# Adding the quarters of a norm's sum with one bf16 product of a rounded and a remaining part

### What does this kernel compute?

```python
def rmsnorm(x, g):
    y = x * lax.rsqrt(jnp.mean(x * x, axis=-1, keepdims=True) + EPS)
    return y * g

def sublayer(x, fn, mod_k, g_pre, g_post, res_weight):
    shift, scale, gate = mod_k[:, 0, None, :], mod_k[:, 1, None, :], mod_k[:, 2, None, :]
    h = rmsnorm(x, g_pre) * (1.0 + scale) + shift
    y = rmsnorm(fn(h), g_post)
    return x + res_weight * gate * y

def swiglu(h, w_in, w_out):            # D_MODEL 1024, hidden 2816
    a, b = jnp.split(h @ w_in, 2, axis=-1)
    return (jax.nn.silu(a) * b) @ w_out

# the state space's inputs, inside s5_mixer
    bu = jnp.einsum('gpn,bsgn->bsgp', b_bar, ug)
```

### What was edited?

The three parts of the change: the quarters are added in bf16, the state space's inputs are handed to the plan in runs of eight products (one bank) and no longer one by one, and the plans of all five engines are new. Of the quarters, each is summed in 32 equal partitions. ScalarE now writes the bank rounded to bf16, and a new VectorE strand `l` writes in bf16: in the lower 16 partitions of each 32 the bank minus its rounded value, in the upper 16 the bank itself (rounded on the way). The product with `ones` (1/1024) then gives 16 times the sum of both, divided by 1024, and the scale 64 in the logarithm's activation makes it the mean. One wait is added ahead of a reload of `x` on SyncE.

```diff
-                w.wait_ge(an, ("parts", s, p, nn))
-                w.wait_ge(vm, "thirty-second")
-                e.matmul(PS(6 + nn), thirty_second, pre_r(nn), start=True, stop=True).then_inc(*pre_sum((s, p, nn, 7)))
+                w.wait_ge(vn, ("parts", s, p, nn))
+                e.matmul(PS(6 + nn), ones, both_parts(nn), start=True, stop=True).then_inc(*pre_sum((s, p, nn, 7)))
...
                             if im and g2:
                                 i.then_inc(*small_mm(("sp", p, blk, pp)))
-                            yield
+                    if pp % 2:
+                        yield
...
-                    e.activation(out=pre_r(nn), in_=PS(6 + nn), func=AF.Copy).then_inc(*an(("parts", s, p, nn)))
+                    e.activation(out=high_part(nn), in_=PS(6 + nn), func=AF.Copy).then_inc(*an(("parts", s, p, nn)))
                     yield
                 w.wait_ge(pre_sum, (s, p, nn, 7))
-                e.activation(out=pre_r(nn), in_=PS(6 + nn), func=AF.Ln, bias=EPS).then_inc(*an(("ln", s, p, nn)))
+                e.activation(out=pre_r(nn), in_=PS(6 + nn), func=AF.Ln, scale=64.0 if (s, p) in QUARTERED else 1.0, bias=EPS).then_inc(*an(("ln", s, p, nn)))
...
+            def low_parts():
+                for s, p in PRES:
+                    for nn in range(2 if (s, p) in QUARTERED else 0):
+                        w.wait_ge(an, ("parts", s, p, nn))
+                        w.wait_ge(l_small, "small")
+                        e.scalar_tensor_tensor(out=both_parts(nn), in0=high_part(nn), scalar=CST.f(o_low, [[1, 1]]), in1=PS(6 + nn), op0=ALU.mult, op1=ALU.add).then_inc(*vn(("parts", s, p, nn)))
+                        yield
...
                 for k in range(8):
                     w.wait_ge(q_act, ("sq", 4, 0, 0, k))
+                    w.wait_ge(vs, ("carry", 3, 1))
                     yield from reload(1, k)
```

The plans differ throughout; the first words of TensorE's show how:

```diff
-d n16 d78 s4 d4 s20 d7 s d2 s d s17 d s5 d7 s4 d4 s4 n2 s16 d6 s4 d2 s2 d s2 d7 s16 d2 s d s d s d s2 d2 s3 d s16
+n4 d n12 d69 s2 d2 s d s2 d5 s3 d3 s3 d s13 d7 s4 d s4 d6 s16 d2 s2 d4 s d s d n s d s d s2 d3 s16 d8 s5 n d s2
```

More of the change, by code:

```diff
@@ L37 @@
 GATED = [(0, j) for j in range(8)] + [(1, j) for j in (1, 2, 3, 4, 5, 6, 7, 0)]
-SMALL = 144 + 48 + 48 + 16 + 4 + 4 + 4
+SMALL = 144 + 48 + 48 + 16 + 4 + 4 + 4 + 4
 LAST = ((0, 512, 4), (512, 256, 5), (768, 128, 6), (896, 128, 7))
@@ L104 @@
     "pe": """
[L105 to L112, removed]
@@ L113 @@
-d40 p d11 p d24 p2
+n4 d n12 d69 s2 d2 s d s2 d5 s3 d3 s3 d s13 d7 s4 d s4 d6 s16 d2 s2 d4 s d s d n s d s d s2 d3 s16 d8 s5 n d s2 d s17 d7 s2 d s d s2 d2 s d s d s d
+s16 d10 s d2 s d2 s5 d s17 d10 s3 d3 s3 d s d2 s d s16 d10 s4 d2 s2 d3 s d s d s16 d4 n d4 n d99 p d8 p d4 p d12 p d12 n2 d6 n d32 n2 d4 n d106 x d x
+d x5 d3 x d2 x2 s d x4 d2 x3 d7 x d5 x d x d4 x3 d2 x d x2 d8 x2 d10 x2 d2 x2 d2 x2 s d x d2 x s d3 x d2 x d s x d x d2 s d x d x s d2 s4 d x s3 d s d
+x2 d x d2 x s d7 x s d2 s3 d s2 d s d s2 d7 p d3 p s5 p d s2 d s2 d2 s d s d p s2 d4 s4 d18 p n2 p d p d2 n d2 p d3 p d2 p d p5 n p d n p2 n d5 p d3 p
@@ new lines @@
+d22 n2 d4 n d10 n2 d2 n d10 s d8 s d7 s4 d s4 d8 s d2 s3 d2 s3 d2 s d2 s d2 s d8 s d6 s d4 s d2 s3 d s4 d16 s d2 s3 d2 s4 d3 s d s d33 p d p2 d10 p
+d20 n2 d5 n d39 n2 d2 n d102 p d7 p d p d2 p d27 n2 d8 n d25 n2 d2 n d197 p d9 p2 d2 p d39 n2 d5 n d30 n2 d24 n d164 p d7 p2 d7 p d18 n2 d9 n d19 n2
+d2 n d65 s2 d3 s d2 s d11 s d3 s d5 s2 d6 s2 d15 s3 d5 s d15 s2 d s2 d4 s2 d13 s2 d12 s2 d6 s d10 s d s2 d26 s d9 s d23 s2 d10 p d4 p2 d5 p d10 p d n2
+d4 n p d6 p2 d4 p d2 p d3 p d2 n2 d2 n d5 p2 d9 p d p d3 p d4 p d6 p d p d2 p d8 n2 d2 n d16 n d n d2 n d14 s2 d11 s d2 s3 d14 s2 d s d s d2 s2 d16 s
@@ L114 @@
+d s3 d10 s d3 s d7 s2 d10 s d s d8 s2 d2 s d2 s d11 s2 d2 s d20 s d2 s d3 s d130 p3 d4 p d11 n d n d3 n d2 n d n d3 n2 d2 n d4 n d n d n d2 n2 d2 n d2
+n d2 n d20 p2 d2 p d42 p d176 p d18 p d39 p d p d44 p d4 p d41 p2
 """,
     "act": """
-s n5 s2 n s n s n4 e3 n3 e n23 e12 s2 e2 s e s6 e2 n3 s n s e n s4 n3 s e n e n s6 n2 e2 n s3 e s4 e s e s e s3 e s2 e2 s3 e s5 e3 s5 e s2 n e3 s n s4
-n e n2 e2 n e2 n3 e n4 e n6 e5 n4 e12 n e n e n e n e n5 e n3 e n3 e n2 e n2 e2 n e n2 e2 n5 e n3 e n2 e n2 e n4 e n4 e25 x10 s x2 s2 x s4 x e s4 e
@@ L118 @@
[L118 to L125, removed]
+s n2 s n2 s3 n e2 n7 e n4 e n21 e8 s e4 s2 e2 s5 n s n2 e s e s2 n2 e n e s2 n s e s e s e n s3 n e s2 n e s e s5 e s2 e s2 e s e s n s2 n e2 s2 n s e
@@ new lines @@
+s2 n s n e s e2 s n2 e s2 e s4 n e2 s3 e s e s e s e2 n4 e n3 e n4 e2 n e n e3 n2 e n e2 n e3 n e4 n2 e3 n3 e n3 e n3 e n4 e n2 e3 n e n3 e3 n e n e n
+e n6 e n2 e n2 e n e n3 e n2 e4 n e4 n e13 x6 e x e x s2 e s4 x s3 e x s11 x s8 x s5 e x s e2 x e x3 s x e2 s2 x s2 x2 e x e x s e s x e3 s n3 e3 n e3
+n2 q n4 q n e2 n e q n3 q e2 n3 e q n e2 q2 e q2 n q3 n2 q n q n e q2 n13 e4 n7 e4 n3 e n2 e n3 e2 n2 e n e2 n2 e n4 e n e2 n e n s2 n e s n s e s e n
+s n2 e n9 e2 s6 n s6 n s3 e s2 e s13 e3 s e2 s e2 s e3 s e5 s2 e34 n e n e4 n3 e n4 e n4 e n2 e2 n3 e n e7 n3 e n2 e n2 e n e n e n2 e n5 e n2 e4 n e
@@ new lines @@
+n e n e5 n e2 n e2 n2 e n e n2 e n e2 n2 e n3 e n e n3 e n2 e2 n e2 n2 e2 n4 e n4 e2 n8 e n e n2 e n2 e n e38 n3 e2 n3 e5 n2 e n e n3 e n3 e n3 e6 n6
+e7 n2 e3 n e n e6 n3 e3 n2 e n e6 n e2 n e n4 e3 n e7 n e n e n e3 n5 e2 n5 e n e n2 e2 n2 e n e n e n4 e n e n5 e2 n3 e n10 e28 s3 e2 s e5 s2 e6 s2
+e2 s2 e4 s e3 s e5 s3 e2 s e2 n4 e n e n3 q n e n3 q e n3 q e n2 q e n q2 n e2 n q n3 e n q2 n e2 n4 e q2 n e n q n3 e q n4 e n4 q e n2 q n2 q n2 e n
+e n e n2 e n5 e3 n2 e n4 e n2 e n2 e2 n2 e n e2 n2 e n4 e n e n4 e n e n2 e3 s e s e3 s e3 s e3 s2 e4 s2 e3 s e2 s2 e4 s e5 s e3 s e4 s e s e9 q e3 q2
@@ L126 @@
+e q e q3 e2 q2 e q e3 q e q3 e2 q2 n6 e n2 e n e n2 e n12 e n e2 n2 e n11 e n e n2 e2 n2 e13 n2 e39 n e n e11 n2 e3 n2 e7 n2
 """,
     "dve": """
-s2 m s66 m n4 m n m5 n s m9 n m5 n g10 s10 g s6 g s3 m s3 g s3 g s7 g s4 g s2 g s6 g s8 g s3 m s3 g s4 g2 s7 g s5 m s g s6 g s3 m g s2 g s3 g s2 m s3
-g s4 m s3 g s3 g s2 g m s3 g s5 m g s2 m s g s3 g m g s2 g n2 m g n4 g n g n2 g m n4 g2 n3 m g m g2 m g2 m g2 m g m g2 m g m g3 m g2 m g2 n5 g n2 m n2
-g n4 g n4 g n3 g n m n g n6 g n3 g n2 g m n4 g n m n2 g m g n5 g n3 g m g3 m g2 m g4 m g12 m g5 m g2 s m2 s25 m s17 m s4 m s2 m g2 m g2 m g4 s17 m s4
@@ L131 @@
[L131 to L138, removed]
@@ L139 @@
-g2 s4 g s17 g s8 g s10 g s5 g s7 g s11 g s5 g s4 g s14 g s5 g s2 g s6 g s11 g s8 g2 s7 g s8 g s4 g s13 g s6 g s4 g s9 g s9 g s5 g36 n4 g n2 g n7 g n2
-g n8 g n2 g n7 g2 n16 g3 n g n g n2 g n4 g n2 g4 n2 g n3 g4 n2 g n7 g3 n8 g38 n3 g n2 g n3 g n3 g n g n2 g n g n g n g n2 g n g n g n g n2 g2 n g n g
-n g n g2 n4
+s15 m s27 m2 s2 m s6 m s2 n s m2 s4 m s m n2 s3 n m s n m2 s m3 n s2 m s m2 s n m2 n s m2 s g6 s2 g s2 g s8 g s3 g s m s2 g2 s5 g s6 g s7 g s2 g s5 g
+s3 m s g2 s4 g s3 g s4 g s7 g s6 g s2 m s g s g s6 m g s7 g s2 g s g s m g s7 g s3 g m s3 g s3 g s m s2 g s5 m s2 g m g s2 m s g2 m s n4 g2 m n g2 n3
@@ new lines @@
+m n g n2 g m n g3 m n2 g m g2 m2 n g3 m g m g m n g3 n g m g n2 g n9 g n3 g2 n2 m n3 l n g n g n m n g n2 g n6 g n m n2 g n g2 n m n g n2 l g3 n2 m g
+n3 g m g2 m g n g2 m n g3 m n g6 m g m g4 m g m2 g2 s g s g s4 m s11 g s2 m s2 g s27 m g m g2 s g m g2 s5 m s12 g s3 g m s9 m s2 g s8 g s m s8 g m s g
+s9 g s m g s4 n s n s2 n s n17 m n l n19 l m n4 m s2 n2 s2 n s2 n m2 s9 n s n2 s n2 s n2 s2 n2 s n s n s n2 s n2 s n2 s n2 s n2 s2 n l n s2 n2 s n2 s
+n s n s n2 s2 n2 s n s n l n3 s n13 s3 g2 n s2 g m g s g s2 g s10 g2 s g s g s9 g m s2 g s2 g m g2 s7 g s2 g s4 g s2 g s4 g m s g s g n3 g n g n2 m n
@@ new lines @@
+g n4 m n g2 n7 g m n2 g2 l m n g2 m n4 g n4 m n g n g n g m g n3 g m n3 g n l g2 n3 g2 m2 g m2 g n g m g2 n m2 g2 n g m g3 n g m2 g2 n m g3 n m g n g
+n3 g m2 n g n2 m g n3 g n4 m n2 g n2 g n2 g n l g n3 g n m n g n9 g m n g2 n3 l g m n2 g n g2 m g n2 m n3 g s g s4 m s4 g2 s5 m s2 g s2 m s14 g s7 g s
+m g s5 g s11 g s12 g s2 g s2 g s3 g s10 g s2 g s2 m g s3 g s5 m s g s6 g s3 m s g s4 g s5 g s m s4 g s3 m s3 g s7 g s5 g s m s2 g s3 m s g s2 g m s5
+g2 s m2 g3 m g m g m g4 n4 m n g n m n m g n3 g n3 g n2 g2 n4 g n g2 l g n3 m n4 g n2 g n2 m g n5 m g2 n3 m g2 n m g l g2 m g m g3 n g m g3 m n g n g2
@@ new lines @@
+m n2 g m g3 m g n g m g2 m2 g2 n m g m g2 m g m g m g2 m g2 m2 g4 m g m g n g2 m n g n2 g n m n2 g n3 g n6 g n g n3 g n m g n l n g m n2 g n s n4 g n3
+g n8 g2 l n3 g2 n2 g m n2 g n m g m g4 s5 g s11 g s g s10 g s2 m g s13 g s3 g s5 m s2 g s g s10 g s3 g s9 g s3 g2 s2 g s g s9 g s4 g s12 g s5 g s4 g
+s3 g s16 g s2 g s2 g s g s g s g s10 g2 s g s6 g2 s4 g s4 g4 n9 g n3 g n4 g n5 g l s n2 s g n6 g n4 g n6 g n g l g2 n5 g2 n6 g n5 g2 n13 l n19 l n7 g
+n g3 s16 g s7 g s2 g s6 g s11 g s5 g s4 g s10 g s g s8 g s2 g s9 g s7 g s8 g s8 g s5 g s3 g s3 g s4 g s4 g s15 g s g s13 g s g s7 g s6 g2 s5 g s8 g s
@@ L142 @@
+g s g s3 g31 n11 g n6 g2 n8 g n8 g n5 g n2 g n5 g n g n2 g2 n2 g n3 g3 n g n g n4 g4 n2 g n g3 n2 g n8 g n g n g n3 g3 n g4 n2 g29 n3 g3 n5 g3 n2 g n
```

(27 more changed lines are left out.)

### What does the profiler show before the change?

How to read it: one execution, slowest core, us unless ns; L and a number is a source line. 1 busy time by engine, 2 the same in 40 slices (tenths; PEclk the granted TensorE clock), 3 DMA queues, 4 the chain that set the end, 5 groups by cost and what they waited for, 6 DMA issues and landing times.

```text
span 2328.9 us, 34324 instructions; the slowest of 8 cores (2322.3 to 2328.9 us)
## 1 busy us (share of the span) xinstructions
PE 2249.8 (97%) x11543; PEld 1035.1 (44%) x11543; DVE 1305.0 (56%) x2336; ACT 950.1 (41%) x1516; POOL 376.5 (16%) x507
## 2 busy tenths in 40 slices
PE   2999999999899999999999999999999999999998
PEld 1444444444344444444444444444444444444447
DVE  6686373338766542778374337295376871284215
ACT  4345164253872741641154117433286451353112
POOL 2111301022000304000400030001300001330112
PEclk8999999999999999999999999999999999999999
DMA  8888768766644667668766677986769866458732
GB/s 255 187 169 172 155 129 186 135 119 135 147 69 85 132 128 137 126 140 184 157 132 130 138 146 156 190 197 135 131 140 218 178 156 108 71 83 180 152 60 85
DMA packets 148044, 333.82 MB, mean 143 GB/s; under 512 B 53665, under 2 KB 62241, under 8 KB 147874
## 3 DMA queue, kind: packets, MB, share of 16 engines
q0 software_dynamic: 50544, 162.19, 44.5%
q1 hardware_dynamic: 97330, 169.43, 23.4%
HBM read 454.35 MB, written 40.40 MB: 212 GB/s over the span
## 4 chain that ended last, share of the span: by engine, by line
PE 87%; DVE 6%; issue 3%; ACT 2%; DMA 2%; DVEq 0%; SPq 0%; ACTq 0%; POOLq 0%
PE ps L472 47%; PE ps L515 21%; PE ps L535 3%; PE ps L667 2%; PE ps L721 2%; PE ps L651 2%; PE ps L585 1%; PE ps L597 1%; DVE xT_sb L1542 1%; PE ps L705 1%; PE ps L841 1%; DVE Yreg L1572 1%; PE ps L573 1%; DMA ring<-ada_r 1%; PE ps L558 1%
## 5 line engine op out<-in xcount | busy, mean ns | idle before, releaser
L472 PE MATMUL ps<-HA,ring 128*128 128x512 bf16 x2752 | 603.8, 379 | 0.7 <-DVE sqt L1472 0.4
L472 PE MATMUL ps<-HB,ring 128*128 128x512 bf16 x2720 | 598.1, 380 | 5.1 <-DMA ring<-win_r 2.3
L515 PE MATMUL ps<-Ureg,ring 128*128 128x512 bf16 x2464 | 540.5, 379 | 0.0
L1458 DVE TENSOR_TENSOR Ureg<-ps,Ureg 128x512 bf16<-128x512 f32 x352 | 240.6, 686 | 412.0 <-PE ps L472 346.6
L1054 ACT ACTIVATE Ureg<-ps 128x512 bf16<-128x512 f32 x352 | 208.0, 595 | 557.7 <-PE ps L472 555.3
L472 PEld LDWEIGHTS ps<-HB,ring 128*128 128x128 bf16 x2720 | 264.2, 98 | 326.2 <-issue 16.0
L472 PEld LDWEIGHTS ps<-HA,ring 128*128 128x128 bf16 x2752 | 266.3, 98 | 320.8 <-issue 7.7
L515 PEld LDWEIGHTS ps<-Ureg,ring 128*128 128x128 bf16 x2464 | 240.6, 98 | 288.8 <-issue 0.5
L2123 POOL DMA_DIRECT2D ring<-win_r x176 | 94.2, 535 | 1059.1 <-PE ps L472 856.1
L1079 ACT ACTIVATE Yreg<-ps 128x512 f32<-128x512 f32 x112 | 66.7, 596 | 406.2 <-PE ps L515 406.2
L1651 DVE SCALAR_TENSOR_TENSOR ring<-ring,cond 128x1024 f32<-128x1024 f32 x128 | 162.7, 1271 | 97.4 <-DMA ring<-ada_r 97.4
(11 more groups left out here) (243 smaller groups left out, 1946.6 us busy)
## 6 DMA issues: line engine op xcount, KB each, us to landing
ring<-win_r POOLq DMA_DIRECT2D x176, 512.0 KB, 6.7
ring<-ada_r SPq DMA_DIRECT2D x128, 512.0 KB, 4.7
ring<-wout_r POOLq DMA_DIRECT2D x112, 352.0 KB, 5.3
Xs_scr<-xT_sb SPq DMA_DIRECT2D x24, 512.0 KB, 8.7
xT_sb<-Xs_scr SPq DMA_DIRECT2D x24, 512.0 KB, 8.6
xT_sb<-x_r SPq DMA_DIRECT2D x16, 512.0 KB, 11.7
xT_sb<-Rd_scr SPq DMA_DIRECT2D x16, 512.0 KB, 6.8
ring<-glu_r POOLq DMA_DIRECT2D x14, 512.0 KB, 6.2
```

The costliest lines, as they stand in the source:

```text
L472: i = e.matmul(PS(bank), rb(("win", s, p, m), k * 256 + which * 128), h_at(s, p, k, nn * 512), start=(k == 0), stop=(k == 7))
L515: i = e.matmul(PS(bank), rb(key, kk * 128), u_at(m, nn), start=(m == 0), stop=(m == NM - 1))
L1458: e.tensor_tensor(out=u_at(m, nn), in0=PS(bank), in1=u_at(m, nn), op=ALU.mult).then_inc(*gt(("gate", s, p, m, nn)))
```

### What were the times without the change?

| what | before |
|---|---|
| time, median of 3 runs | 2334.59 us |
| time, fastest run | 2333.0 us |
| span of the profiled execution, slowest core | 2328.9 us |
| spans of the 8 cores | 2322.3 to 2328.9 us |
| TensorE, products (PE) | 2249.8 us busy, 97% |
| VectorE (DVE) | 1305.0 us, 56% |
| ScalarE (ACT) | 950.1 us, 41% |
| GpSimd (POOL) | 376.5 us, 16% |
| mean granted TensorE clock, by core | 0.992 to 0.993 |
| chain that ended last | PE 87%, DVE 6%, issue 3%, ACT 2%, DMA 2% |

### Did it help?

Change in run time: +2.4%.

The changed kernel took 2380.2, 2395.7 and 2399.2 us (2399.22 us is the median of all five executions) against 2335.2 us of the kernel before in the same job; the ratio is 1.0239, 95% interval 1.0196 to 1.0281.

The account below looks back on a forecast made before the run. The prediction took TensorE, busy 2249.8 of 2328.9 us, to set the pace. From 2334.6 us it took 11.4 (bf16 products), 1 (inputs in runs of eight) and 1 (new turns), giving 2321 us, range 2311 to 2331 us.

Parts of the forecast that it names:

- The step that failed: New order of turns: shifts gaps of the opening and waits around the mixers a few us either way; 1 us gain counted.
- The prediction's reason: Both layers between the opening and last output: TensorE almost without a gap, busy 2249.8 of 2328.9 us.
- The gain: Product adding the four quarters: one bf16 product instead of float32 gives back 0.63 us, 18 give 11.4 us.
- I count nothing: Added VectorE operation between ScalarE's copy and the product: about 0.7 us, 18 times or 13 us; no cost counted.
- The strongest way to the other side: Replanned turns meet a later row scale; TensorE waits about 1.5 us at 18 halves, 27 us in total: 2349 us.
- The state-space inputs in runs of eight: State-space inputs, already mostly in runs of 16 products: fixing them in runs of eight gives perhaps 1 us in sum.

### Why was the prediction wrong?

The prediction was 2321 us with a range of 2311 to 2331 us; the changed kernel took 2380 to 2399 us.

**The main cause: the new turns,** the order that the plans give to the work of all five engines. With the turns of before and the bf16 quarters and the added SyncE wait kept, the kernel took 0.9968 of the time before (0.9931 to 1.0006), and with the new turns and the float32 product 1.0222 (1.0063 to 1.0382). The whole change took 1.0239. The bf16 product has no part in the loss.

**The step that failed** was the one that set the new order of turns at "a few us either way" and counted 1 us of gain for it. Measured by stretch, each with bf16 quarters: the new order up to 112 us alone gave 1.0021; from 1490 us on alone about 1.0074 (2350.3 against 2333.0 us, without an interval); from 112 us to the end 1.0167. The old order everywhere, but with the table's copies spread as in the changed kernel, gave 0.9984. Against that, it is 0.4% for the opening, 0.9% for the end and, as the difference of 1.0167 and 1.0074, 0.9% for the middle. That parts add was tried once: opening and end in the new order and the middle in the old gave 1.0109, where the parts give 1.0111. All three add to 0.9984 + 0.0037 + 0.0090 + 0.0093 = 1.0204, at the lower end of the interval of 1.0239 (1.0196 to 1.0281). The prediction's reason was that TensorE was busy without a gap. That says how well the old order fitted its transfers; it says nothing of another order. On an engine that is 97% busy, new turns can hardly win and can easily lose.

**How one such loss comes about.** Between 400 and 500 us TensorE stood 14.6 us on core 2 where it had stood 0.5 us. SyncE was held for 20.3 us by one copy of the state space's table, 256 KB in pieces of 256 bytes (on five other cores for 15 to 19 us by the spill of `x` behind two such copies); the next modulation tile was issued behind it; VectorE had the product with that tile ahead of the gates, its operations that free TensorE's banks. Three runs take the links apart. With the copies at these places on SyncE (two of them holding it for 20.7 us) but the old order on every other engine, TensorE did not wait there and the kernel took 0.9984. With all eight copies moved together to about 220 us and the rest of the new order, the wait fell from 14.0 to 3.9 us, and one of 7.9 us came up earlier. With two of VectorE's products with modulation tiles moved five and seven gates later, and old order up to 112 us, the wait near 430 us went, but six of eight cores then waited 7 to 10 us for another late transfer, and the ratio fell only from 1.0167 to about 1.014. This wait is therefore a fit between two engines' orders, not a property of one. The Trainium skill (DMA: Bandwidth & Descriptors, Issuing engines are not separate DMA queues) says that the sequencer's time to start a transfer is usually small beside the transfer. Here the issue of a modulation tile took 0.33 us (median of 128) against 4.6 us to its landing, which agrees, but this copy held its engine for 20.3 us, and no copy of the table took more than 29.4 us to land, so the measurement decides.

**The gain was counted with the right size and lost on the way.** The prediction took 0.85 us for the float32 product, 0.217 us for the bf16 one, 18 times, 11.4 us. The trace confirms 0.21 to 0.23 us for the new product; of the 18 old ones, the 17 with no wait behind them held up the stream for 0.85 to 0.94 us each, so 11.4 us was nearly 1 us too little. The Trainium skill (FP8 and Floating Point Precision, TensorE Precision Notes) puts a true float32 product at four passes through the array, and 0.85 / 0.217 = 3.9 agrees. But the prediction's "I count nothing" for the added VectorE step was wrong where the product keeps its place: with the old turns TensorE waited 9.5 us in 11 places for that step (core 2), where it had waited 1.4 us for ScalarE's copy. 11.4 - 8.1 = 3.3 us are left, and the run with old turns and spread table copies measured 3.7 us (0.9984, 0.9972 to 0.9996). The new turns do cure this, with 1.2 us of waits or less; they give back more elsewhere. With the new turns, cores 4 to 7 ended at 2355.6 to 2366.7 us with bf16 and at 2361.8 to 2382.2 us with float32, one profiled execution each, which agrees with a gain near 11 us that the new turns' own losses cover.

**The strongest way to the other side** was named as waits of 1.5 us at each of 18 halves, to 2349 us, because the new turns meet a later row scale. That mechanism exists at a third of the size (9.5 of 27 us), and with the old turns, not with the new ones (1.2 us). The loss came another way, from turns that have nothing to do with the row scale.

**The state-space inputs in runs of eight** were given 1 us. The order after 1490 us, of which they are a part, took 17 us more than before, 21 us more than old turns with bf16 quarters; the runs did not separate the fixed runs from the new order of the engines there. What TensorE waits for in that stretch, with the new order from 1490 us on alone, is above all the return of the state space's outputs (7.7 us) and inputs (4.7 us on core 6) from memory. Which engine's turn makes them late was not tried.

**The slowest cores.** In the profiled execution two cores of one die had a granted clock of 0.81 from about 85 to 260 us, right behind a wait of 4.5 us, and ended 24 to 42 us behind the others. This is neither of the two levels, 1.2 and 2.4 GHz, nor a mixture of them: 32 products in a row on core 0, from 145.47 to 153.87 us, start 0.26 us apart, where eight took 0.217 us each before. The Trainium skill (TensorE: Matmul & The Clock Gate, Seeing it yourself) describes a peak-current limit of 13/16 = 0.8125 for a whole die under dense products; the 0.81 agrees, but here the two other cores of that die showed 1.00 in the same stretch. It came again on the same two cores with the table's copies together (0.81 from 100 to 260 us), and on no core in the profiles of the other eight runs. Nor does the wait alone bring it: three more cores of the changed kernel waited 3.9 to 4.7 us at that place and had 1.00 from 100 to 180 us, and so had a core that waited 5.2 us there and had the old order behind it. But a late pair of cores is not bound to cores 0 and 1, nor to the new turns. In another execution of the changed kernel cores 2 and 3 ended last (2387.4 and 2394.1 us at mean clocks of 0.972 and 0.976), in one with float32 quarters cores 6 and 7 (2405.6 and 2407.1 us, 0.976), and in one of the kernel before cores 2 and 3 (2361.1 and 2364.6 us at 0.978 and 0.979, all others below 2334). Each run has one profile, so why it comes was not settled, nor whether the new turns make it more frequent; about 1.0239 - 1.0204, or 8 us, of the measured ratio is left for it, within the interval.

### What carries over to other kernels?

A new static order of all engines is a change by itself, and its price must not be set at zero because the busiest engine looks gapless: follow the transfers whose issue stands behind others, and see which engine has their consumer in front of work that the busiest engine needs. Test an arithmetic change with the old order first, then the order in stretches; a kernel can be cut wherever the work up to that point needs nothing from behind it. An operand that goes through one more engine needs its consumer moved back by as much, or part of the gain turns into a wait (8.1 of 11.4 us here).

### What did the hardware show that was not expected?

- One transfer from memory to memory of 256 KB in 256-byte pieces, issued right behind spills of 512 KB, held the issuing engine for 20.3 us (18.2 us in the run with old turns); before, at 202 to 221 us, each such transfer held it 4.8 us at most, but the eight together 17.7 us. On other cores the issue behind the transfers was held instead, a spill for up to 19.0 us. Where the copies stand is what differs; the cause was not tried.
- A wait of 14 to 17 us costs TensorE more than itself: from 440 to 460 us, the window in which it ends, the granted clock of core 2 was 0.83 in the changed kernel (71 products in 17.6 us of busy time) and 0.65 with the old order up to 112 us, and 1.00 before (92 products in 19.9 us).
- The granted clock stood at 0.81 for 160 us on two cores of a die while the other two had 1.00.
